# Expert weights read in 16 KB rows with permuted operands, other banks for scatter and gather, and products that begin on half of their operands

### What is the reference?

```python
def grouped_moe(x, router_w, router_bias, w_gate, w_up, w_down):
    ...
    aff = jax.nn.sigmoid((x2 @ router_w).astype(jnp.float32))
    ...
    gates = jnp.sum(jax.nn.one_hot(e_idx, N_EXPERTS, dtype=jnp.float32) * w[..., None], axis=1)

    def step(acc, ew):
        g_e, wg_e, wu_e, wd_e = ew
        h = jax.nn.silu(x2 @ wg_e) * (x2 @ wu_e)
        return acc + (h @ wd_e) * g_e[:, None].astype(x2.dtype), None

    out, _ = lax.scan(step, jnp.zeros_like(x2), (gates.T, w_gate, w_up, w_down))
    return out.reshape(bsz, seq, d)

# x = layer_norm(ALPHA * x + ffn, ...)   with w_gate, w_up (16, 1024, 512) and w_down (16, 512, 1024) per layer
```

### What does the change do?

The rows of an expert's weights are dealt to the partitions in another way: partition p takes 8 neighbouring rows of gate and up (4 of down), which are 16 KB in one piece, in place of rows 128 apart. The contraction index of step k on partition p is then 8p + k, not 128k + p, so the operands are permuted to match: GpSimd's affine step writes the token tensor with its columns permuted, the sum with the residual reads it back so, and VectorE writes the hidden tensor with its columns permuted. In PSUM, the scatter takes banks 2 to 5, the two halves of the gather take banks 6 and 4, and the router takes bank 0. The dense products wait for the halves of their operands apart: for the first two banks of the transposed input before the first half of the weight rows, for the other two before the second, and for the low part of the weights only before the third of the three products. The router does the same by banks. The optional order argument of the product is used nowhere.

```diff
-            use(("router", l), 4)
+            use(("router", l), 0)
...
-                use(("xg", l, 0, b), 6)
+                use(("xg", l, 0, b), 6 - 2 * b)
...
-                    use(("xg", l, u + 1, 1), 6)
+                    use(("xg", l, u + 1, 1), 4)
...
-                    use(("sc", l, u, t, h), 4 + h)
+                    use(("sc", l, u, t, h), 2 + 2 * t + h)
...
-            return a[f"moe_w_{kind}"][l].rearrange("e (k p) n -> p e k n", p=P)
+            return a[f"moe_w_{kind}"][l].rearrange("e (p k) n -> p e k n", p=P)
...
+        def by_row(x):
+            return x.rearrange("p t (c k) -> p t c k", k=KD) if len(x.shape) == 3 else \
+                x.rearrange("p (c k) -> p c k", k=KD)
+
+        def in_rows(x):
+
+            return x.rearrange("p t (k c) -> p t c k", k=KD)
...
-                g.tensor_tensor(xtok[:], res[:], gr, ALU.mult).then_inc(sem(f"ln{n}_tok"), 1)
+                gr, br = (by_row(r[:, k, :]).unsqueeze(1).broadcast_to([P, NT, P, KD]) for k in range(2))
+                x = in_rows(xtok[:])
+                g.tensor_tensor(x, by_row(res[:]), gr, ALU.mult).then_inc(sem(f"ln{n}_tok"), 1)
                 pool.wait_ge(sem(f"ln{n}_tok"), 1)
-                g.tensor_tensor(xtok[:], xtok[:], br, ALU.add).then_inc(sem(f"ln{n}_tok"), 1)
+                g.tensor_tensor(x, x, br, ALU.add).then_inc(sem(f"ln{n}_tok"), 1)
...
-                    pe.wait_ge(lo_made[hb], nth_split(label, i) + 1)
+                    opening, closing = (hb not in [o[0] for o in some] for some in (order[:at_], order[at_ + 1:]))
+                    if opening:
+                        pe.wait_ge(hi_made[hb], nth_split(label, i) + 1)
+                        if arrives is not None:
+                            for b in (2 * hb, 2 * hb + 1):
+                                freed(pe, (arrives, b))
...
+                    for n, (x_, w_) in enumerate(((xh, wh), (xl, wh), (xh, wl))):
+                        if n == 2 and opening:
+                            pe.wait_ge(lo_made[hb], nth_split(label, i) + 1)
...
-            have_T("x")
             pe.wait_ge(sem("c0"), 2)
-            pw1("a", 0)
+            pw1("a", 0, arrives="x")
...
-                for t in range(NT):
-                    for k in range(KD):
+                for k in range(KD):
+                    if k % 2 == 0:
+                        freed(pe, (n, k // 2))
+                    for t in range(NT):
...
-                    linear_T(name, (name, half), 4 * half)
+                    linear_T(name, (name, half), 4 * half, arrives="ln1" if (name, half) == ("k", 0) else None)
...
-                linear_tok(("wo", half), ("wo", half))
+                linear_tok(("wo", half), ("wo", half), arrives=None if half else "o")
...
-            linear_tok("ikw", "ikw", IKW)
+            linear_tok("ikw", "ikw", IKW, arrives="rm0")
...
-                linear_tok(("out", h), ("out", h))
+                linear_tok(("out", h), ("out", h), arrives=None if h else "mixed")
...
-            mlp(0, first=True)
+            mlp(0, first=True, arrives="rm1")
...
-                                ins = v.scalar_tensor_tensor(res[:, t, cols], xtok[:, t, cols], ALPHA, b, ALU.mult, ALU.add)
+                                n = slice(h * HALF // KD, (h + 1) * HALF // KD)
+                                ins = v.scalar_tensor_tensor(by_row(res[:])[:, t, n, :], in_rows(xtok[:])[:, t, n, :], ALPHA,
+                                                             b.rearrange("p (c k) -> p c k", k=KD), ALU.mult, ALU.add)
...
-                    free(v.scalar_tensor_tensor(hx[:, u % 2, :], sg[:, u % 2, :], slot_gates[:, u % 2, :],
-                                                bank(("up", l, u))[:], ALU.mult, ALU.mult), ("up", l, u))
+                    free(v.scalar_tensor_tensor(hidden_rows(hx[:, u % 2, :]), by_hidden(sg[:, u % 2, :]),
+                                                slot_gates[:, u % 2, :], by_hidden(bank(("up", l, u))[:]),
+                                                ALU.mult, ALU.mult), ("up", l, u))
```

More of the change, by code:

```diff
@@ L844, in tok @@
                 pool.wait_ge(sem(f"ln{n}_xhat"), NT)
-                gr = r[:, 0:1, :].broadcast_to([P, NT, D])
-                br = r[:, 1:2, :].broadcast_to([P, NT, D])
-                g.tensor_tensor(xtok[:], res[:], gr, ALU.mult).then_inc(sem(f"ln{n}_tok"), 1)
+                gr, br = (by_row(r[:, k, :]).unsqueeze(1).broadcast_to([P, NT, P, KD]) for k in range(2))
+                x = in_rows(xtok[:])
+                g.tensor_tensor(x, by_row(res[:]), gr, ALU.mult).then_inc(sem(f"ln{n}_tok"), 1)
                 pool.wait_ge(sem(f"ln{n}_tok"), 1)
-                g.tensor_tensor(xtok[:], xtok[:], br, ALU.add).then_inc(sem(f"ln{n}_tok"), 1)
+                g.tensor_tensor(x, x, br, ALU.add).then_inc(sem(f"ln{n}_tok"), 1)
                 if n == 0:
@@ L1358, in transposes @@
                     full(last, (name, b))
-            def have_T(name):
-                for b in range(4):
-                    freed(pe, (name, b))
             masks = blockmask[:, 0:4, :].rearrange("p n t -> p (n t)")
@@ L1371, in warm, with split_product @@
                     mm(bank(label)[:, 0:cols], ident[:], moving[:, 0:cols], start=True, stop=True)
[L1373 to L1380, removed]
-                        between()
-                    pe.wait_ge(lo_made[hb], nth_split(label, i) + 1)
+            def split_product(label, units, w_moves, xh=x_hi, xl=x_lo, i=0, start=True, stop=True, between=None,
+                              steps=None, arrives=None, order=None):
+                rows_, n_units = half_rows(label), len(units)
+                order = order or [(hb, u) for hb in range(2) for u in range(n_units)]
+                for at_, (hb, u) in enumerate(order):
+                    if (hb, u) == (1, 0) and between is not None:
+                        between()
+                    if steps is not None:
+                        steps(hb, u)
+                    opening, closing = (hb not in [o[0] for o in some] for some in (order[:at_], order[at_ + 1:]))
[4 more added lines that the diff above has]
+                                freed(pe, (arrives, b))
@@ L1384, in split_product @@
                     wide_ = dict(n=blocks[label]["cols"])
                     wh, wl = (part(w, label, hb).rearrange("p (k n) -> p k n", **wide_).bitcast(F32R) for w in (w_hi, w_lo))
[L1386 to L1408, removed]
@@ L1410, in linear_tok @@
-            def linear_tok(name, label, cols=HALF, bias=None, i=0, between=None):
+                    use_, cols, xs, ws, *place = units[u]
+                    at, opens, closes = place or (0, True, True)
+                    if hb == 0 and start and opens:
+                        claim(pe, use_, i)
+                    for n, (x_, w_) in enumerate(((xh, wh), (xl, wh), (xh, wl))):
+                        if n == 2 and opening:
+                            pe.wait_ge(lo_made[hb], nth_split(label, i) + 1)
+                        for k in range(rows_):
+                            xk = x_[:, hb * rows_ + k, xs].bitcast(F32R)
+                            wk = w_[:, k, ws]
+                            still, moving = (xk, wk) if w_moves else (wk, xk)
+                            last = mm(bank(use_)[:, at:at + cols], still, moving,
+                                      start=start and opens and (hb, n, k) == (0, 0, 0),
+                                      stop=stop and closes and (hb, n, k) == (1, 2, rows_ - 1))
+                        if n == 1 and closing:
+                            last.then_inc(hi_read[hb], 1)
@@ L1412, in linear_tok @@
+                    if hb == 0 and closing:
+                        last.then_inc(lo0_read, 1)
+                    if hb and not isinstance(blocks[label]["read"], str):
+                        if closes:
+                            full(last, use_)
+                    elif hb and closing:
+                        last.then_inc(sem(blocks[label]["read"]), 1)
+            def linear_tok(name, label, cols=HALF, i=0, **more):
                 whole = name if isinstance(name, tuple) else (name,)
@@ L1413, in linear_tok, with linear_T @@
                 split_product(label, [((*whole, t), cols, slice(t * P, (t + 1) * P), slice(0, cols)) for t in range(NT)],
-                              True, i=i, bias=bias, between=between)
-            def linear_T(name, label, n0=0):
+                              True, i=i, **more)
+            def linear_T(name, label, n0=0, **more):
                 split_product(label, [((name, n0 + n), T, slice(0, T), slice(n * P, (n + 1) * P)) for n in range(4)],
-                              False)
+                              False, **more)
@@ L1425, in _, with pw1 @@
             warm(("pw1", "a", 0, 0), 3, xtok[:, 0, 0:HALF])
-            def pw1(kind, half):
+            def pw1(kind, half, **more):
                 split_product(("pw1", kind, half),
@@ L1516, in norm_T @@
```

(37 more changed lines are left out.)

### What does the profiler show before the change?

How to read it: one execution, slowest core, us unless ns; L and a number is a source line. 1 busy time by engine, 2 the same in 40 slices (tenths; PEclk the granted TensorE clock), 3 DMA queues, 4 the chain that set the end, 5 groups by cost and what they waited for, 6 DMA issues and landing times.

```text
span 1448.7 us, 15752 instructions
## 1 busy us (share of the span) xinstructions
PE 1331.7 (92%) x6512; PEld 897.3 (62%) x6512; DVE 636.9 (44%) x966; ACT 452.4 (31%) x710; POOL 141.5 (10%) x90
## 2 busy tenths in 40 slices
PE   7999899999979898899999879979999898899998
PEld 7886644444439766644444438866587645687776
DVE  3896311112154564411122144628468735545444
ACT  3695110111023453110111023452255411334332
POOL 5000200000000000200000000025066302000000
PEclk9999899999999958799999998989799999999999
DMA  9703989999974505679999964514033314336360
GB/s 339 245 1 126 368 317 393 393 393 395 396 270 170 175 0 184 223 296 393 394 393 394 395 230 153 176 59 174 1 106 127 116 58 174 116 117 230 118 232 29
DMA packets 134657, 321.23 MB, mean 222 GB/s; under 512 B 4007, under 2 KB 4404, under 8 KB 134202
## 3 DMA queue, kind: packets, MB, share of 16 engines
q1 hardware_dynamic: 131440, 308.57, 57.7%
q0 software_dynamic: 2592, 11.42, 2.2%
q10 hardware_dynamic: 554, 0.23, 0.1%
HBM read 317.02 MB, written 3.18 MB: 221 GB/s over the span
## 4 chain that ended last, share of the span: by engine, by line
PE 64%; SPq 13%; DVE 13%; ACT 4%; DMA 4%; issue 2%; POOL 1%; DVEq 0%; ACTq 0%; POOLq 0%
PE bank L1395 31%; PE bank L1558 13%; SPq L700 13%; PE bank L1463 3%; PE bank L1550 3%; PE bank L1847 3%; DMA arena<-in_moe_w_down_dram 3%; PE bank L1371 2%; PE bank L1694 1%; DVE arena L2447 1%; DVE w_lo L641 1%; ACT w_hi L913 1%; PE bank L1600 1%; PE bank L1712 1%; DVE arena L1966 1%
## 5 line engine op out<-in xcount | busy, mean ns | idle before, releaser
L913 ACT ACTIVATE w_hi<-ring 128x2048 fp32r<-128x2048 f32 (+1 forms) x96 | 180.2, 1882 | 284.2 <-PE bank L1395 259.9
L641 DVE TENSOR_TENSOR w_lo<-ring,w_hi 128x2048 fp32r<-128x2048 f32 (+1 forms) x76 | 170.3, 2243 | 202.2 <-ACT w_hi L913 201.8
L1395 PE MATMUL bank<-w_hi,x_hi 128*128 128x512 f32 (+1 forms) x432 | 121.3, 404 | 22.0 <-DVE x_lo L1921 10.9
L1395 PE MATMUL bank<-w_hi,x_lo 128*128 128x512 f32 (+1 forms) x432 | 118.1, 397 | 0.0
L1395 PE MATMUL bank<-w_lo,x_hi 128*128 128x512 f32 (+1 forms) x432 | 117.1, 394 | 0.0
L1558 PE MATMUL bank<-ring,moe_x 128*64 128x512 f32 x384 | 113.0, 594 | 3.5 <-DMA arena<-in_moe_w_up_dram 1.9
L1558 PE MATMUL bank<-arena,moe_x 128*64 128x512 f32 x384 | 113.0, 594 | 2.0 <-DMA arena<-in_moe_w_up_dram 2.0
L641 POOL TENSOR_TENSOR w_lo<-ring,w_hi 128x2048 fp32r<-128x2048 f32 x20 | 94.9, 4745 | 145.8 <-ACT w_hi L913 145.8
L1395 PEld LDWEIGHTS bank<-w_hi,x_hi 128*128 128x128 f32 x432 | 81.2, 196 | 42.1 <-issue 18.6
L2132 DVE TENSOR_TENSOR y_r<-bank,y_r 128x512 fp32r<-128x512 f32 x32 | 22.1, 692 | 174.4 <-ACT y_r L913 174.4
L1395 PEld LDWEIGHTS bank<-w_hi,x_lo 128*128 128x128 f32 x432 | 83.9, 197 | 17.5
(11 more groups left out here) (328 smaller groups left out, 1961.9 us busy)
## 6 DMA issues: line engine op xcount, KB each, us to landing
ring<-in_w_in_dram SPq DMA_DIRECT2D x15, 2048.0 KB, 7.8
ring<-in_moe_w_gate_dram SPq DMA_DIRECT2D x12, 2048.0 KB, 18.9
arena<-in_moe_w_down_dram SPq DMA_DIRECT2D x12, 2048.0 KB, 19.4
arena<-in_moe_w_gate_dram SPq DMA_DIRECT2D x12, 2048.0 KB, 20.3
ring<-in_moe_w_down_dram SPq DMA_DIRECT2D x12, 2048.0 KB, 19.8
ring<-in_moe_w_up_dram SPq DMA_DIRECT2D x12, 2048.0 KB, 19.1
arena<-in_moe_w_up_dram SPq DMA_DIRECT2D x12, 2048.0 KB, 20.0
wslots<-in_moe_w_up_dram SPq DMA_DIRECT2D x8, 2048.0 KB, 19.6
```

What stands on the lines that cost most here:

```text
L641: ops.tensor_tensor(part(w_lo, label, hb).bitcast(F32R), ring_half(label, hb), part(w_hi, label, hb), ALU.subtract).then_inc(lo_made[hb], 1)
L913: return s.activation(dst, src, ACT.Copy)
L1395: last = mm(bank(use_)[:, at:at + cols], still, moving, start=start and opens and (hb, n, k) == (0, 0, 0), stop=stop and closes and (hb, n ...
```

### How long did it take before?

| what | value |
|---|---|
| time, median of 3 runs | 1447.67 us (1445.93 to 1449.92) |
| the profiled execution's own time, and its span | 1450.38 us, 1448.7 us |
| TensorE busy (PE) | 1331.7 us, 92% of the span |
| VectorE, ScalarE, GpSimd busy | 636.9, 452.4, 141.5 us |
| bytes by DMA, mean rate | 321.23 MB, 222 GB/s |
| packets, and those under 8 KB | 134657, 134202 |
| share of the chain that ended last: PE, SyncE's queue, DVE, DMA | 64%, 13%, 13%, 4% |
| dense products (L1395) waiting for the low parts made in L1915, behind the layer norms | 6.1 us in 2 waits |
| the affine step on GpSimd in layer 1 (L847, L849) | 4.51 us from 590.78, 4.50 us from 595.37 |
| the first selection and gather behind it | from 606.89 us |

### What was expected?

It took weight loads to bind the second half of each expert stage, and TensorE's operand waits at stage joints elsewhere. 15 + 6 + 10 = 31 us off 1447.7 gave 1417 us, 8 times in 10 between 1402 and 1436.

### Did it help?

The edit saved 2.7% of the run time.

The changed kernel takes 1408.36 us, the median of 4 runs (1403.28 to 1409.90), against 1446.8 us beside it; the ratio is 0.973 with a 95% interval of 0.970 to 0.976. It is faster by some 39 us.

What follows compares the result with a forecast made beforehand.

Steps and rivals of the forecast that it cites:

- The load rate: Expert weight loads: 16 KB rows would run at an estimated 426 GB/s, 29.5 us a pair, against 388 and 409 before.
- the rival: Weight loads: 16 engines reading 16 KB rows collide, about 360 GB/s, kernel 1472 us; slower by over 0.3% had chance 0.06.
- First term: Second half of each expert stage: with longer rows the loads no longer bind; 7.5 us a layer, 15 in all.
- Second term: TensorE's waits for the gather's bank (4.9 us) and the scatter's two (4.4): about 6 of 9.3 us comes out.
- Third term: Waits for low operand halves (10.9 us) and at layer norms (6.1): about half back, with the router some 10 us.
- ended over 5 us before its reader: GpSimd's affine step, now writing with a stride: said to have ended over 5 us before its reader.

### Why the prediction came out as it did

The time of 1408.4 us lies in the range of 1402 to 1436, 9 us under the 1417 that was forecast. The kinds of gain were named rightly, and two of their three sizes were off: the first by 6 us too large, the second by 15 too small. That the sum still fell into the range is in part luck, as the two misses point opposite ways.

**The main cause.** An expert stage goes by the slower of two paces, the loading of a pair and TensorE's work on it, and the change shortened both. Before, a pair of experts took 29.0 us until the loads bound, and then about 32 us, the time to load it. With 16 KB rows alone the loads fell out of the chain, but TensorE's 29.02 us remained, and the kernel gained 8.8 us. With the new banks of gather and scatter and the half starts (products that begin on half of their operands), but the old rows, the pair fell to 27.80 us only until the loads bound, and the expert stages took 231.7 us, 1.5 less than before. Rows and banks together shortened the two stages by 25.8 us and the kernel by 29.9 us; the half starts, with the router's new bank, added 9.7. What a part is worth depends on what stands beside it: the rows brought 8.8 us to the kernel before, and 21.8 where the rest of the change stood already (17.8 us off without them, 39.6 with them).

**The load rate: right.** The forecast worked out 426 GB/s for 16 KB rows from the difference between 2 KB rows (388) and 4 KB rows (409). From 191 to 290 us of the trace after, the slices read 410 to 437, 428 in the mean, and no expert load is left in the chain. So the rival, that 16 KB rows collide and the rate falls to some 360, did not come about.

**First term, the loads no longer bind: 15 us forecast, 8.8 measured** with the rows alone. In layer 0 the end of the last down product was set at 404.5 us; it came at 407.96. Of the 3.5 us between, 1.3 are a stage that began later: the work ahead of it, which the rows leave alone, came 1.9 later in this execution and GpSimd's step took 1.0 longer, of which a quicker first gather (16 products in 2.03 us, before 3.56) gave 1.5 back. Another 0.7 is the first scatter, 3.5 us in place of 2.8, as it waited for two strided sums of VectorE (2.01 us). And 1.4 is the last pair, where nothing covers the way from the up to the down product: it took 2.9 us there (from 7.04 us after 390.94 to 400.86), where the forecast put 1.5. The strided write of the hidden tensor on VectorE is part of it: 1.11 us, before 0.75. In layer 1 the last down product also took 8.80 us at a granted clock of 0.81, where the forecast put 7.0; in layer 0 it took 7.10 at 1.00.

**Second term, the banks: 6 us forecast, 21 measured** on top of the rows, about 17 of it in the pairs (1.22 us for each of 7 pairs in 2 layers); the other 4 are no more than the intervals of the two ratios leave open. This is the step that was furthest off. It took two thirds of 9.3 us from the list of TensorE's waits for the gather's and the scatter's banks. But that list takes the ends of matmuls from a model, and so shows only the part of a bank's turn that no matmul record covers; in the gather, the hidden transposes were recorded during ScalarE's copy. The chain of waits shows the whole turn: 0.61 us for ScalarE's copy between the halves of the gather and 0.70 us for VectorE's sum between the scatter's tiles, 1.31 us a pair. With the new banks the scatter got 0.70 us shorter and the gather with the transposes 0.51, together the 1.22 that came out.

**Third term, the half starts: 10 us forecast, 9.7 measured**, together with the router's new bank. The waits for low halves went from 17.0 to 9.4 us. At three joints (behind either expert stage, and from the k to the wo product) the changed kernel is 6.2 us quicker than the kernel with rows and banks. Where the rest lies is not shown. The profile of rows and banks is of its fastest run (1412.69 us, the other three 1417.41 to 1417.85), and the two profiled spans differ by 4.1 us only, the medians by 9.1. In these profiles the last down products of the two stages give 3.4 us, 7.10 us each at a granted clock of 1.00 for 8.80 at 0.81, a part that the half starts leave alone; and from the transposes behind the layer norm to the first gate product the changed kernel loses 6.8 us over both layers. So the size was right, but the traces place only some two thirds of it at the waits it was forecast from; the rest may be luck.

The router's part of it was lost. In layer 1 the router's products began 1.3 us sooner after the transposes and took 2.1 us less (3.72 us at a granted clock of 1.00, before 5.86 at 0.61; with VectorE's wait moved they took 4.78, so this is not all the change's own). And yet the choice of experts began 14.0 us after the last wo product and not 12.9 as before.

**GpSimd's step "ended over 5 us before its reader": wrong.** That looked at the gather. VectorE's choice of experts stands behind the step too: in layer 1 it began 0.04 us after the step's end before the change (599.91 against 599.87 us) and 0.03 us after it since. The second, strided step takes 5.52 us, before 4.50, so the choice begins 1 us later, and an earlier router changes nothing. With VectorE's wait moved to where it first reads the result, the time stayed at 1408.4 us, since VectorE's first addition then ran into GpSimd's step and lasted 3.57 us.

### What carries over to other kernels?

Where two bounds lie within a tenth of each other (32 us of loading, 29 us of TensorE), take them down together: over the two expert stages the first alone brought 9 us and the second 3, both brought 26. Price a bank's turn by the chain of waits of a stretch where the engine itself sets the pace, not by the list of waits. Before a step on another engine is called covered, look for every instruction that begins at its end, not only for the one that reads it.

### What did the runs show of the hardware?

Rows of 2, 4 and 16 KB load at 388, 409 and about 428 GB/s. On each of 16 engines that is 84.5, 160.2 and 612.5 ns a row. The first two give, as an estimate, a fixed 8.7 ns a row and 37.9 ns for each KB; 16 KB would then take 614.8 ns, or 426 GB/s, so a fixed cost of some 9 ns fits all three. The Trainium skill, page "HBM Reference", section "Specifications (TRN2)", has a core that streams alone at about 425 GB/s, bounded by its 16 DMA engines; the 428 GB/s here agree.

GpSimd's add in place took 5.52 us when it read and wrote the token tensor at a stride of 512 bytes and 4.50 us without; its multiply, which only writes with the stride, 4.55 against 4.51. That running add blocked a VectorE addition of two SBUF operands outright, 3.57 us for one of 0.19. The Trainium skill, page "SBUF — State Buffer", section "Who interferes with whom", has a VectorE instruction with two SBUF inputs contend with a GpSimd instruction that reads SBUF, and calls the contention an exclusive lock; the 3.57 us, to the end of GpSimd's step, agree.

Behind the router TensorE fell to the lower of its two clock levels (1.2 GHz of 2.4) with the change and without it. Stretches of layer 1, first two of the kernel before, then three of the changed kernel (us; us, busy us of PE, PEld, DVE, ACT, POOL; granted clock; DMA):

```profile
599.50:604.60 5.10, 5.10 (x7) 2.02 (x7) 3.86 (x19) 0.20 (x1) 0.38 (x1) 0.50 0.22 80
607.50:615.50 8.00, 6.60 (x34) 6.02 (x34) 1.07 (x4) 1.25 (x3) 0.00 (x0) 0.57 0.00 0
```

```profile
580.20:584.43 4.23, 0.04 (x2) 0.00 (x1) 3.15 (x16) 0.00 (x0) 0.56 (x1) 0.90 0.02 8
584.43:588.75 4.32, 3.48 (x17) 3.41 (x17) 1.81 (x10) 0.00 (x0) 0.00 (x0) 0.50 0.00 0
588.75:595.70 6.95, 6.22 (x33) 6.05 (x34) 1.07 (x4) 1.27 (x3) 0.00 (x0) 0.64 0.00 0
```

The gather's 32 products took 6.60 us before, at a granted clock of 0.57 over their stretch, and 6.23 us in the changed kernel at 0.64. With rows and banks alone they took 3.82 us at 1.00. In the changed kernel TensorE had idled 4.2 us ahead of the ranking, but that this took the clock is not shown: before the change the clock was at 0.50 while TensorE was busy throughout, and with VectorE's wait moved the gather of layer 0 took 5.40 us though no idle time stood ahead of the ranking. Nor is it shown that these microseconds belong to the change and not to the single execution: each kernel has one profile here.
